# A streaming-encoder block on eight cores: output projection by column group, its residual and weights asked for one by one, gate bounds computed behind the values

**Profiler page.** The page is one execution under the profiler, slowest core; times in us unless marked ns, Lnnn a source line. Parts: engine busy times, 40 slices in busy tenths (PEclk is TensorE's granted clock), DMA queues, the critical chain, the costliest instruction groups (busy, mean ns, idle before and its releaser), DMA issues.

```text
span 2105.5 us, 32925 instructions; the slowest of 8 cores (2097.8 to 2105.5 us)
## 1 busy us (share of the span) xinstructions
PE 1950.7 (93%) x11144; PEld 981.0 (47%) x11144; DVE 1065.0 (51%) x1800; ACT 699.5 (33%) x1221; POOL 96.7 (5%) x183
## 2 busy tenths in 40 slices
PE   4999999999998889999977969999999999999994
PEld 3895444445454544444433434444444444444441
DVE  3444766733334444444411455555555555555557
ACT  4553555524444532222200342222222222222223
POOL 2000000000000000000000000000000000000000
PEclk9999999999999989999999979999999999999997
DMA  8541223323123254445185222444444444444433
GB/s 205 140 118 31 49 43 61 64 57 64 29 44 68 40 101 82 77 84 90 31 163 157 41 41 51 80 81 81 81 81 81 83 83 84 84 82 84 84 71 160
DMA packets 28955, 169.91 MB, mean 81 GB/s; under 512 B 3840, under 2 KB 3840, under 8 KB 15104
## 3 DMA queue, kind: packets, MB, share of 16 engines
q0 software_dynamic: 24480, 146.81, 38.4%
q1 hardware_dynamic: 4320, 21.01, 2.8%
HBM read 289.44 MB, written 8.39 MB: 141 GB/s over the span
## 4 chain that ended last, share of the span: by engine, by line
PE 86%; DMA 4%; DVE 3%; issue 3%; ACT 2%; another core or an unknown queue 1%; DVEq 0%; SPq 0%; ACTq 0%; POOLq 0%
PE psum L752 28%; PE psum L826 21%; PE psum L503 9%; PE psum L518 7%; PE psum L783 5%; PE psum L485 5%; PE psum L513 4%; PE psum L813 4%; DMA arena<-xw 2%; DVE arena L1288 1%; PE psum L655 1%; DMA arena<-seen 1%; PE psum L472 1%; PE psum L675 1%
## 5 line engine op out<-in xcount | busy, mean ns | idle before, releaser
L752 PE MATMUL psum<-arena 128*128 128x512 bf16 x2688 | 631.2, 382 | 14.2 <-DVE arena L1422 12.6
L826 PE MATMUL psum<-arena 128*128 128x512 bf16 x2048 | 479.0, 381 | 4.1 <-DMA arena<-w_down 4.1
L1543 DVE TENSOR_TENSOR arena<-arena,psum 128x512 f32<-128x512 f32 x512 | 343.6, 686 | 215.5 <-PE psum L826 211.3
L752 PEld LDWEIGHTS psum<-arena 128*128 128x128 bf16 x2688 | 264.0, 98 | 335.3 <-issue 22.8
L826 PEld LDWEIGHTS psum<-arena 128*128 128x128 bf16 x2048 | 200.9, 98 | 248.1 <-issue 8.2
L503 PE MATMUL psum<-arena 128*128 128x512 bf16 x1024 | 230.6, 379 | 0.0
L518 PE MATMUL psum<-arena 128*128 128x512 bf16 x640 | 147.1, 385 | 14.5 <-ACT arena L1032 9.0
L503 PEld LDWEIGHTS psum<-arena 128*128 128x128 bf16 x1024 | 97.6, 98 | 111.1
L813 PE MATMUL psum<-arena 128*128 128x512 bf16 x512 | 118.5, 394 | 24.3 <-DVE arena L1504 22.5
L783 PE MATMUL psum<-arena 128*128 128x512 bf16 x512 | 120.9, 379 | 1.3 <-ACT arena L1043 1.3
L485 PE MATMUL psum<-arena 128*128 128x256 bf16 x1024 | 116.8, 276 | 1.1 <-ACT arena L878 1.1
(11 more groups left out here) (173 smaller groups left out, 1674.1 us busy)
## 6 DMA issues: line engine op xcount, KB each, us to landing
arena<-w_up POOLq DMA_DIRECT2D x32, 1024.0 KB, 12.0
arena<-w_down POOLq DMA_DIRECT2D x64, 512.0 KB, 6.7
arena<-xw POOLq DMA_DIRECT2D x16, 1024.0 KB, 6.2
arena<-w_gate POOLq DMA_DIRECT2D x16, 1024.0 KB, 10.2
arena<-w_rec POOLq DMA_DIRECT2D x8, 1536.0 KB, 11.9
arena<-w_qk POOLq DMA_DIRECT2D x8, 1024.0 KB, 8.6
arena<-w_br POOLq DMA_DIRECT2D x16, 512.0 KB, 7.7
arena<-w_out POOLq DMA_DIRECT2D x4, 2048.0 KB, 26.5
```

What stands on the lines that cost most here:

```text
L752: ins = pe.matmul(bank, lhsT=lhs[:, k, :], rhs=rhs[:, k, :], start=first and k == 0, stop=k == 7, skip_group_check=not first)
L826: ins = pe.matmul(B[5 + n % 3], lhsT=hid[fb % 2][:, k, tt * 128:(tt + 1) * 128], rhs=wdn[cg][:, k, :], start=k == 0, stop=k == 3)
L1543: dve.tensor_tensor(out=hv, in0=hv, in1=B[5 + DOWN_AT[fb, tt, cg] % 3], op=ALU.add).then_inc(md.inc("d", fb, tt, cg), 1)
```

**Timings so far.**

- time, median of 3: 2108.03 us (2107.78 to 2109.63)
- profiled execution: 2107.4 us, span of its slowest core 2105.5 us
- TensorE busy: 1950.7 us, 93% of the span
- VectorE, ScalarE busy: 1065.0 us, 699.5 us
- projection matmuls (L813): x512, 118.5 us busy, 24.3 us idle before them, 22.5 of it released by VectorE's additions (L1504)
- first Strassen products of gates and MLP (L752): x2688, 631.2 us busy, 14.2 us idle before them
- residual loads (8 of 1,024 KB) in 1040 to 1260 us: median 59.2 us from issue to landing
- w_out loads (3 of 2,048 KB) in the same stretch: median 32.3 us

**Task.**

```python
def reference(x, w_in, lb_logits, ..., w_up, w_down, norm_final_w):
    lb = cumsum(softmax(lb_logits, axis=0), axis=0)[0]
    u = rms_norm(x, norm_mix_w)
    z = u @ w_in                       # q/f/i/gate of HGRN2, q/k/v of attention, branch gates
    f = sigmoid(hf); g = lb + (1.0 - lb) * f
    ...                                # HGRN2 scan -> y_a, chunked band attention -> y_b
    merged = gate_a * (y_a @ w_branch_a) + gate_b * (y_b @ w_branch_b)
    h = x + merged @ w_out             # 2048 x 2048: the output projection
    u = rms_norm(h, norm_mlp_w)
    h = h + square(relu(u @ w_up)) @ w_down      # 2048 -> 8192 -> 2048
    return rms_norm(h, norm_final_w)
```

**Modification.**

1. Column groups 0 and 1 of the projection run over all eight row tiles, then group 2 and 3 over row tiles 0 to 3, then the two groups of each later row tile side by side, with the transposes (T) of the earlier rows between them. Seven of the eight row tiles are turned inside OUT, not four.
2. The residual comes in eight pieces of four row tiles by one column group (1,024 KB each, rows of 2 KB), in the order in which chains use them, each asked for when the one before has landed. The w_out groups 2 and 3 are asked for when the one before has landed.
3. The first chain waits for the first half of the last merge; the second half is waited for at chain (0, 4).
4. `xn2` has three buffers, not two. The operand sums of the MLP's rows (`TM_`) lie in `MG` and are computed by quarters of 128 columns; the weight sums of the first pair come ahead. The product (p1, 1) is moved ahead of the last transpose.
5. The five small loads at the start: the norm weights come first with a counter of their own, and ScalarE and VectorE wait for that one alone, just before its first use. The gate bounds (two exponentials, sums, reciprocals) are computed after the values, where ScalarE has a table with the exponential loaded anyway.

```diff
-OUT = [("o", 0, t) for t in range(8)] + [("o", c, t) for c in (1, 2, 3) for t in range(4)]
-OUT += [("o", 1, 4), ("o", 1, 5), ("T", 0), ("o", 1, 6), ("T", 1), ("o", 1, 7), ("o", 2, 4), ("T", 2), ("o", 2, 5), ("T", 3)]
-OUT += [("o", 2, 6), ("o", 2, 7)] + [("o", 3, t) for t in range(4, 8)]
+OUT = [("o", c, t) for c in (0, 1) for t in range(8)] + [("o", 2, t) for t in range(4)]
+OUT += [("o", 3, 0), ("o", 3, 1), ("o", 3, 2), ("T", 0), ("o", 3, 3), ("T", 1), ("o", 2, 4), ("T", 2), ("o", 3, 4), ("T", 3)]
+OUT += [("o", 2, 5), ("o", 3, 5), ("T", 4), ("o", 2, 6), ("o", 3, 6), ("T", 5), ("o", 2, 7), ("o", 3, 7), ("T", 6)]
+RES = [(0, 0), (0, 1), (1, 0), (1, 1), (2, 0), (3, 0), (2, 1), (3, 1)]
...
+PE_MLP = MLP[:2] + [("up", "p1", 1)] + [x for x in MLP[2:] if x != ("up", "p1", 1)]
...
-        xn2 = [at(x * KB, [2048], BF16) for x in (1, 203)]
-        TM_ = [at(103 * KB + 8192 * i, [8, 512], BF16) for i in range(4)]
+        xn2 = [at(x * KB, [2048], BF16) for x in (1, 199, 203)]
+        TM_ = [MG[:, 8 * (i % 2):8 * (i % 2) + 8, 512 * (i // 2):512 * (i // 2) + 512] for i in range(4)]
...
@@ SyncE
-                for tt in range(8):
-                    if tt == 4:
+                for i, (cg, th) in enumerate(RES):
+                    if i:
+                        sp.wait_ge(*hl[i - 1].at())
+                    if i == 1:
                         sp.wait_ge(*gp.at("a1", 15))
-                    sp.dma_start(out=hres[:, tt, :], in_=xw[1024 + tt * 128:1024 + (tt + 1) * 128, :]).then_inc(hl[tt].inc(), 16)
+                    src = xw[1024 + 512 * th:1536 + 512 * th, cg * 512:(cg + 1) * 512].rearrange("(t p) c -> p t c", p=128)
+                    sp.dma_start(out=hres[:, 4 * th:4 * th + 4, cg * 512:(cg + 1) * 512], in_=src).then_inc(hl[i].inc(), 16)
@@ GpSimd
                 pool.wait_ge(*gp.at("p3", 15))
+                pool.wait_ge(*wol[1].at())
                 pool.dma_start(out=WO[2], ...)
                 pool.wait_ge(*gp.at("a1", 15))
                 pool.wait_ge(*gd.at("m1", 15))
+                pool.wait_ge(*wol[2].at())
                 pool.dma_start(out=WO[3], ...)
@@ TensorE
                     elif n == 0:
+                        pe.wait_ge(*gd.at("m0", 15))
+                        pe.wait_ge(*gd.at("c11", 15))
+                        pe.wait_ge(*ga.at("r21", 15))
+                    elif n == 3:
+                        pe.wait_ge(*gd.at("c12", 15))
+                    if (cg, tt) == (0, 4):
                         pe.wait_ge(*gd.at("m1", 15))
-                        pe.wait_ge(*ga.at("r21", 15))
...
-                turn_rows(4)
-                for n, item in enumerate(MLP):
-                    if n == 1:
-                        turn_rows(5)
-                    elif n == 2:
-                        turn_rows(6)
+                for n, item in enumerate(PE_MLP):
+                    if n == 3:
                         turn_rows(7)
@@ ScalarE
-                act.preload_act_table_set("natural_log_exp_and_others")
-                act.wait_ge(*cdve.at("sub"))
-                ... the two Exp (e1, e2); they now stand after FIRST, behind the load of "exp_and_others"
                 act.preload_act_table_set("sqrt_and_others")
                 act.wait_ge(*cdve.at("eps"))
-                act.wait_ge(*cdma.at(4))
                 norm_in(0)
                 norm_in(1)
+                act.wait_ge(*cwl.at())
@@ VectorE
+                def row_sums(i):
+                    own = slice(128 * i, 128 * i + 128)
+                    ...
+                    dve.wait_ge(*op_.at("o", 3, 4 + i))
+                    dve.tensor_tensor(out=TM_[0][:, :, own], in0=b12[:, :, own], in1=b11[:, :, own], op=ALU.subtract)...
+                    ... TM_[2], TM_[1], TM_[3] likewise
                 for item in OUT:
                     if item[0] == "T":
                         rows_in(item[1])
+                        if item[1] == 6:
+                            norm_mid(7)
+                        if item[1] >= 4:
+                            row_sums(item[1] - 4)
                         continue
...
-                    if cg == 0:
-                        dve.wait_ge(*hl[tt].at())
-                    else:
-                        dve.wait_ge(*od.at("o", cg - 1, tt))
+                    dve.wait_ge(*hl[RES.index((cg, tt // 4))].at())
                     dve.tensor_tensor(out=hv, in0=hv, in1=B[O_AT[cg, tt] % 6], op=ALU.add)...
+                    if (cg, tt) in ((3, 1), (3, 2), (3, 3)):
+                        norm_mid(tt - 1)
+                    elif cg == 2 and tt >= 4:
+                        norm_mid(tt - 1)
+                    if (cg, tt) == (2, 7):
+                        for name in ("s1", "s2", "s3", "s4"):
+                            up_sum(name, 0)
-                norm_mid(4)
-                norm_mid(5)
-                rows_in(4)
-                ...
                 rows_in(7)
+                row_sums(3)
```

More of the change, by code:

```diff
@@ L181, in C @@
             return Count(nc, es, name, known, step)
-        cdma, cpool, cdve, cact = C("cdma", 16), C("cpool"), C("cdve"), C("cact")
+        cwl, cdma, cpool, cdve, cact = C("cwl", 16), C("cdma", 16), C("cpool"), C("cdve"), C("cact")
         xl = [C("xl%d" % i, 16) for i in range(3)]
@@ L298, in _ @@
             def _(sp):
-                for i, (dst, src) in enumerate(((lbl, lbl_d), (hgw, hgw_d), (wcols, wcols_d), (crep, crep_d), (seen, seen_d))):
+                sp.dma_start(out=wcols, in_=wcols_d).then_inc(cwl.inc(), 16)
+                for i, (dst, src) in enumerate(((lbl, lbl_d), (hgw, hgw_d), (crep, crep_d), (seen, seen_d))):
                     sp.dma_start(out=dst, in_=src).then_inc(cdma.inc(i), 16)
@@ L795, in turn_rows @@
                     for k in range(16):
-                        ins = pe.transpose(out=bf(6 + k // 8)[:, k % 8 * 128:(k % 8 + 1) * 128], in_=xn2[tt % 2][:, k * 128:(k + 1) * 128],
+                        ins = pe.transpose(out=bf(6 + k // 8)[:, k % 8 * 128:(k % 8 + 1) * 128], in_=xn2[tt % 3][:, k * 128:(k + 1) * 128],
                                            identity=ident_b)
@@ L848, in _ @@
             def _(act):
-                act.preload_act_table_set("natural_log_exp_and_others")
-                act.wait_ge(*cdve.at("sub"))
-                act.activation(out=lbw[:, 8:16], in_=lbw[:, 0:8], func=AF.Exp, scale=-1.0).then_inc(cact.inc("e1"), 1)
-                act.wait_ge(*cact.at("e1"))
-                act.activation(out=lbw[:, 0:8], in_=lbw[:, 0:8], func=AF.Exp).then_inc(cact.inc("e2"), 1)
                 act.preload_act_table_set("sqrt_and_others")
                 act.wait_ge(*cdve.at("eps"))
-                act.wait_ge(*cdma.at(4))
                 def norm_in(r):
@@ L889, in _ @@
                 act.preload_act_table_set("exp_and_others")
+                act.wait_ge(*cdve.at("sub"))
+                act.activation(out=lbw[:, 8:16], in_=lbw[:, 0:8], func=AF.Exp, scale=-1.0).then_inc(cact.inc("e1"), 1)
+                act.wait_ge(*cact.at("e1"))
+                act.activation(out=lbw[:, 0:8], in_=lbw[:, 0:8], func=AF.Exp).then_inc(cact.inc("e2"), 1)
                 def tanh_in(n, c):
@@ L1086, in norm_mid @@
                     act.wait_ge(*od.at("o", 3, tt))
-                    if tt >= 2:
-                        act.wait_ge(*op_.at("T", tt - 2))
-                    act.activation(out=xn2[tt % 2], in_=hres[:, tt, :], func=AF.Square, accum_out=ssq2[:, tt:tt + 1]).then_inc(oa.inc("sq", tt), 1)
+                    if tt >= 3:
+                        act.wait_ge(*op_.at("T", tt - 3))
+                    act.activation(out=xn2[tt % 3], in_=hres[:, tt, :], func=AF.Square, accum_out=ssq2[:, tt:tt + 1]).then_inc(oa.inc("sq", tt), 1)
                     act.wait_ge(*oa.at("sq", tt))
@@ L1101, in _ @@
                 norm_mid(1)
-                for tt in range(8):
-                    rows_in(tt)
+                norm_mid(2)
+                rows_in(0)
+                norm_mid(3)
+                rows_in(1)
+                for tt in range(2, 8):
                     if tt + 2 < 8:
+                        rows_in(tt)
                         norm_mid(tt + 2)
+                rows_in(6)
+                rows_in(7)
                 def squared(i, q, fi, th):
@@ L1176, in _, with norm_rows @@
                 dve.memset(zero_c, 0.0).then_inc(cdve.inc("zero"), 1)
-                dve.wait_ge(*cdma.at(4))
-                dve.tensor_tensor(out=lbw[:, 0:8], in0=lbl[:, 8:16], in1=lbl[:, 0:8], op=ALU.subtract).then_inc(cdve.inc("sub"), 1)
+                def norm_rows(r):
+                    dve.wait_ge(*n1a.at("sd", r))
+                    dve.reciprocal(out=rstd1[:, r:r + 1], in_=sd1[:, r:r + 1]).then_inc(n1d.inc("r", r), 1)
+                    dve.wait_ge(*n1d.at("r", r))
+                    dve.tensor_scalar(out=xn[r % 2], in0=xt[r % 3], scalar1=rstd1[:, r:r + 1], scalar2=None, op0=ALU.mult).then_inc(n1d.inc("x", r), 1)
+                norm_rows(0)
+                norm_rows(1)
```

(54 more changed lines are left out.)

**Effect.** Run time went down by 1.5%.

The ratio to the kernel before is 0.9847 (95% interval 0.9823 to 0.9871): from 2108.8 us to about 2076.6, 32 us less. The executions this rests on took 2074.83 and 2078.61 us. In the other four one die ran at a lower granted clock (2176 to 2440 us); they are left out, and the profile after, whose cores 4 to 7 were disturbed, is read on core 2 of the undisturbed die. Core 2 is read in every other kernel too, so that like stands beside like; its span fell from 2103.9 to 2072.9 us.

What follows compares the result with a forecast made beforehand. The prediction took transfers and short chains, not TensorE's arithmetic, to bound the kernel where the change acts. Projection 23.5, tail 21.9 and start 4 sum to 49.4 us, from 2108.0 to 2058.6; predicted 2059 us, range 2044 to 2077.

Steps and rivals of the forecast that it cites:

- What bounds the kernel there: Where the change acts: the kernel waits for transfers and short chains, not TensorE's arithmetic; some 31.5 of the projection's 145.7 us are lost.
- The start: Kernel start: waiting for the fifth small load and two exponentials falls away, 5 us less 1 given back, 4 us gained.
- The projection: Projection: residual asked for piece by piece cuts a loss of 31.5 us to 8, so 23.5 us gained.
- 25 us for the first piece: Projection: the first residual piece, competing with one w_out group only, lands in 25 us; a stall of a few us.
- way to the other side: Projection: 2 KB-row pieces take 20 us apiece beside w_out, w_up and w_down loads; about 2124 us; slower 0.03.
- The tail: Behind the projection: earlier transposes and sums leave about 3.5 us idle; gain 19.8 plus 2.1, together 21.9 us.
- the next sixteen products: Behind the projection, after the first sixteen products: 3.46 us instead of 5.57.

**Why the time is 2077 and not 2059 us.**

**The largest part of the gain that a run shows** is the way in which the residual and w_out are asked for: the residual in pieces of four row tiles by one column group, and each piece and each w_out group asked for when the one before has landed. With this alone put into the kernel before, the time fell by 17 us (ratio 0.9920, 0.9903 to 0.9938) and the projection from 146.2 to 128.9 us. The new start alone gave 8 us (0.9962). These two leave about 7 of the 32 us for the new order of chains with its earlier norms and sums. That share is a difference, not a run of its own, but the traces bear it out: on core 2 the new order took 16.5 us out of the stretch behind the projection and made the projection 8.7 us longer (137.6 us for 128.9), with two more transposes in it and waits of 0.6 to 3.0 us ahead of four of its six.

**The main reason why it is not 2059 us** is that the loads of the next stage ran beside a piece of the residual that TensorE was waiting for. Holding back two of them took off another 14 us (0.9779); the projection's paragraph below has the numbers.

**The range.** The forecast was 2059 us with a range of 2044 to 2077. The ratio puts the time at 2076.6, 0.4 us inside its end, and one of the two executions behind it took 2078.61. The direction was right and the gain was two thirds of the forecast; that the time still lies in the range is luck in part.

**What bounds the kernel there.** The prediction said: transfers and short chains, not TensorE's arithmetic. That holds. Before, the eighth to eleventh chains waited 9.9, 7.7, 3.0 and 4.8 us for rows of the residual (core 2); after, one chain waits 11.9.

**The start: 4 us forecast.** The size is right or somewhat low: alone it measured 8 (4.4 to 11.4), inside the whole change 3.7 on core 2. The way was another. The prediction took 5 us for the small load and the exponentials and gave 1 back where the exponentials now stand. On core 2 ScalarE's first square moved from 22.75 to 8.27 us, 14.5 earlier. But the recurrence began only 8.7 us earlier (155.37 for 164.08; 5.9 to 9.8 on the four cores of die 0): the chain of waits had moved to a transfer, the fourth row tile's, which took 18.9 us to land. Where the exponentials now stand, TensorE goes from the last value product (to 155.32) to the recurrence without a gap, so the 1 us given back there is not seen in the trace. At the end of the gates between 3.7 and 6.8 us were left on the four cores of die 0.

**The projection: 23.5 us forecast. This is the step that failed.** The prediction had a loss of 31.5 us shrink to 8, with 25 us for the first piece, a few us of stall behind it and as much again later. Counted in the same way on core 2 (time from the last gate product, less 110.6 for the matmuls and 0.89 for each transpose inside), the loss went from 33.9 to 21.5: 12.4 won. The first piece took 15.4 us and stalled nothing. The third took 27.95 and cost TensorE 11.87 us: it was asked for at 1088.9, just behind 4 MB (as written) that GpSimd had asked for at 1086.2 to 1087.8, the last w_out group and two w_up loads. The fate of each piece follows what else is under way: alone 5.64 us, beside one w_out group of 2 MB 15.4 to 17.4, beside those 4 MB 27.95, with everything asked for at once 42.96. The prediction named the w_up loads only in its way to the other side; its sum went by when the pieces are needed, 14 us apart, and priced nothing that runs beside the later ones. The gain itself had moved these loads: they wait for the end of the eighth chain. In the kernel before, with its early stalls, they were asked for at 1103.3; now the eighth chain ends at about 1085.1 (128 matmuls of 0.216 us after 1057.43), and GpSimd asks for them right behind the last w_out group.

Holding the two w_up loads back until the sixth piece had landed, with no other edit, brought the third piece to 16.09 us, the stall to 1.60, the loss to 8.1 and the time to about 2063.4 us (0.9779), 14 us lower by the ratios and within 5 of the forecast. So the transfers could do what the prediction asked of them, but not in the order in which this change asks.

The 25 us for the first piece rested on a misread row. The prediction has the old first row land some 36 us after its request, when six banks were already full. VectorE's timeline of the core that it read (before, core 6: start us, us, engine, line, operation) shows when rows of the residual were there, for each addition waited for one:

```profile
1084.12 0.69 DVE L1504 TENSOR_TENSOR arena<-arena,psum 128x512 f32<-128x512 f32 x1 [18.51 <-DMA arena<-xw]
1099.30 0.69 DVE L1504 TENSOR_TENSOR arena<-arena,psum 128x512 f32<-128x512 f32 x1 [14.49 <-DMA arena<-xw]
1110.72 0.69 DVE L1504 TENSOR_TENSOR arena<-arena,psum 128x512 f32<-128x512 f32 x1 [10.74 <-DMA arena<-xw]
```

The requests began at 1062.37, so the first row took some 22 us, the second some 36, and the transfer of 47.31 us is the third row's. Six chains had run by about 1087, so the first row was in time; the chains waited for the later ones.

The Trainium skill, page "DMA: Bandwidth & Descriptors", section "Issuing engines are not separate DMA queues", says that what SyncE and GpSimd ask for runs on the same 16 engines and interleaves. The trace agrees: a piece on SyncE's queue went from 5.64 to 27.95 us by what GpSimd's queue had asked for.

**One by one against piece by piece.** With the pieces kept and all requests made at once, the changed kernel lost 8 us by the median of its cores (4 by its slowest core) and kept some 28 of its 32 us. One-by-one requests bring the first piece forward, from 42.96 us after its request to 15.38. The shape seems to be worth something too: a piece of four row tiles by one column group lets four chains go at once, and one stall of 21.5 us stood there in place of the four of the kernel before that add up to 25.4. No run has the shape without the waits in the old order, so how the 17 us divide between the two is not shown.

**The tail: 21.9 us forecast, 16.4 measured.** On core 2 the idle time between the last projection matmul and the first product that needs the rows' sums was to fall from 23.3 to 3.5 us; it fell from 23.4 to 7.0, and the next sixteen products again took 5.8 us where 3.46 had been forecast, at a granted clock of 0.84 in that stretch. VectorE's list shows where most of the 3.5 us idle that are too many may lie. The timeline of VectorE, after, core 2:

```profile
1195.08 0.69 DVE L1443 TENSOR_TENSOR arena<-arena 128x1024 bf16<-128x1024 bf16 x1
...
1197.08 0.68 DVE L1457 TENSOR_TENSOR arena<-arena 128x1024 bf16<-128x1024 bf16 x1
1197.68 0.68 DVE L1547 TENSOR_TENSOR arena<-arena,psum 128x512 f32<-128x512 f32 x1
```

The four weight sums (L1443 to L1457) stand ahead of the addition of the last chain (L1547), which begins 2.7 us after that chain's last matmul (1194.98), and the last row's norm, transpose and sums all follow from it. With these sums and the rows' sums put back to their old place behind the last rows, that addition began 0.2 us after the last matmul, but all of them then stood in the tail itself (19.5 us for 13.9); the projection was shorter by about as much, and the total hardly moved (0.9856). No run moves the weight sums alone.

**The sum.** The forecast was 4 + 23.5 + 21.9 = 49.4 us of gain; on core 2 it was in the same terms 3.7 + 12.4 + 16.4 = 32.5, of which 1.5 did not reach the end: the rest took 864.0 us for 864.1, though one product (eight matmuls, 1.7 us) had already been done ahead of it. Where that went was not followed.

**What to carry to other kernels.**

A transfer lands when what was asked for beside it lets it: before a load is moved, list everything else that is under way at its request, on every queue, and price it by the trace's own landing times with and without company. Loads that nobody needs soon (here the next stage's weights, free to start by a semaphore) are the first to hold back behind those that a full set of banks waits for: one wait was worth 14 us. Ask also what the change itself lets go earlier: here the end of the early stalls brought those loads forward by 17 us, onto the third piece. Work that is pulled ahead of a tail on an engine with a fixed list delays what stands behind it: here four sums ahead of the last addition held it for 2.6 us, and sums between the last chains cost the projection about what they saved behind it.

**What the chip showed beside this.**

- A piece of 1 MB beside one load of 2 MB (4 MB read in f32, written as bf16) took 15.4 to 17.4 us, about that load's own 15.9 to 17.0. Alone it takes 5.64 us, so at half of that rate it would have landed after 11.3: beside the larger load it got less than half. Whether that comes from its 2 KB rows or from the 4 MB that the other load reads was not tried.
- The gain at the start differed from core to core. At the start of the recurrence it was 6.8, 9.8, 8.7 and 5.9 us on cores 0 to 3, at the end of the gates 6.8, 5.7, 3.7 and 5.5. Core 2 had a granted clock of 0.91 in 640 to 680 us and 0.79 in 720 to 760, in attention, where before it had 1.00 and 0.87:

```profile
720.00:760.00 40.00, 28.17 (x271) 18.69 (x271) 21.70 (x41) 18.95 (x33) 2.26 (x4) 0.79 0.53 89
```
